# Forget logits of a hybrid decoder layer: sixteen split passes, or two rounds of four 32-column tiles on raw x

## The diff under test

The forget weights are multiplied by g_mix in float32 (one VectorE operation) and multiplied with raw x, straight from the ring slots, in full precision. The eight pieces go in two rounds of four: each of the four products of a round writes 8 rows at 0, 32, 64 and 96 of the bank, and the second round adds to the first. A round follows the last key pass of pieces 3 and 7. The slots of xT are given back only after its round as well. ScalarE copies three groups of rows instead of one, and C0 has three additions instead of one.

```diff
-            wf = early.enter_context(nc.sbuf_tensor("wf", [P, KT, ZLOW + NH], F32R))
+            wf = early.enter_context(nc.sbuf_tensor("wf", [P, KT, NH], F32))
...
                         sp.wait_ge(split, SPLITS[BEFORE[r]])
+                        if RING[BEFORE[r]][0] == "xT":
+                            sp.wait_ge(z_done, RING[BEFORE[r]][1] // 2 + 1)
...
-            act.wait_ge(z_done, 1)
-            nc.scalar.activation(fz[1], YB[ZLOW:ZLOW + NH, :], ACT.Copy).then_inc(z_low, 1)
+            act.wait_ge(z_done, 2)
+            for q, part_ in enumerate((fz[1], fz[2], s_low[0:NH, :])):
+                nc.scalar.activation(part_, YB[32 * (q + 1):32 * (q + 1) + NH, :], ACT.Copy).then_inc(z_low, 1)
...
                     nc.vector.tensor_tensor(fz[3], YB[0:NH, :], fz[1], ALU.add).then_inc(f_dve, 1)
-                    dve.wait_ge(f_dve, 1)
+                    for n, part_ in enumerate((fz[2], s_low[0:NH, :])):
+                        dve.wait_ge(z_low, n + 2)
+                        dve.wait_ge(f_dve, n + 1)
+                        nc.vector.tensor_tensor(fz[3], fz[3], part_, ALU.add).then_inc(f_dve, 1)
+                    dve.wait_ge(f_dve, 3)
...
-            pe.wait_ge(wf_lo, 1)
+
+
+            def forget_logits(n):
+
+                pe.wait_ge(wf_gained, 1)
+                for q in range(4):
+                    k = 4 * n + q
+                    last = nc.tensor.matmul(YB[32 * q:32 * q + NH, :], wf[:, k, :],
+                                            entry(RPOS[("xT", k // 2)])[:, (k % 2) * SEQ:(k % 2 + 1) * SEQ],
+                                            start=n == 0, stop=n == 1)
+                last.then_inc(z_done, 1)
+
             wh, wl = w_view(0, "F")
             for k in range(KT):
                 pe.wait_ge(split, X_PIECE[k])
-                nc.tensor.matmul(YB[0:ZLOW + NH, :], wf[:, k, :], x_l[:, k, :], start=k == 0, stop=False)
-                last = nc.tensor.matmul(YB[0:ZLOW + NH, :], wf[:, k, :], x_h[:, k, :], start=False, stop=k == KT - 1)
-                if k == KT - 1:
-                    last.then_inc(z_done, 1)
...
                 last = mm3(PJ[0][:, :], wh[:, k, :], wl[:, k, :], x_h[:, k, :], x_l[:, k, :], k == 0, k == KT - 1)
-            last.then_inc(used, 1)
+                if k == KT - 1:
+                    last.then_inc(used, 1)
+                if k % 4 == 3:
+                    forget_logits(k // 4)
```

More of the change, by code:

```diff
@@ L358, in hymba_layer @@
         CLOW, CPACK = 32, 48
-        ZLOW = 32
         def carried(t, d, hh):
@@ L467, in hymba_layer @@
         gf_landed, out_stored = sem("gf_landed"), sem("out_stored")
-        zeroed, sel_ready, wf_hi, wf_lo = sem("zeroed"), sem("sel_ready"), sem("wf_hi"), sem("wf_lo")
+        zeroed, sel_ready, wf_gained = sem("zeroed"), sem("sel_ready"), sem("wf_gained")
         xo_scaled, xo_hi, xo_lo = sem("xo_scaled"), sem("xo_hi"), sem("xo_lo")
@@ L664, in _ @@
         def _(pool):
-            for t in (wf, c_hl, q_h, q_l, qc):
+            for t in (c_hl, q_h, q_l, qc):
                 v = t[:, :, :].rearrange("p a b -> p (a b)") if len(t.shape) == 3 else t[:, :]
@@ L742, in _ @@
             act.wait_ge(vec_landed, 16)
-            act.wait_ge(zeroed, 1)
-            nc.scalar.activation(wf[:, :, 0:NH], vec[:, V_WF:V_WF + KT * NH].rearrange("p (k n) -> p k n", n=NH),
-                                 ACT.Copy).then_inc(wf_hi, 1)
             def round_xt(i):
@@ L837, in _ @@
                     b = vec[0:NH, V_B:V_B + 1]
-                    act.wait_ge(f_dve, 2)
+                    act.wait_ge(f_dve, 4)
                     nc.scalar.activation(fz[0], fz[3], ACT.Abs, bias=b).then_inc(f_act, 1)
@@ L844, in _ @@
                 elif kind == "C3":
-                    act.wait_ge(f_dve, 5)
-                    act.wait_ge(zeroed, 6)
+                    act.wait_ge(f_dve, 7)
+                    act.wait_ge(zeroed, 5)
                     nc.scalar.activation(c_hl[0:NH, :], fz[3], ACT.Copy).then_inc(c_hi, 1)
@@ L1088, in _ @@
         def _(dve):
[L1089 to L1092, removed]
+            dve.wait_ge(vec_landed, 16)
+            nc.vector.tensor_tensor(wf[:, :, :], vec[:, V_WF:V_WF + KT * NH].rearrange("p (k n) -> p k n", n=NH),
+                                    vec[:, V_MIX:V_MIX + KT].unsqueeze(2).to_broadcast([P, KT, NH]), ALU.mult)\
+              .then_inc(wf_gained, 1)
             def cut_xt(i):
@@ L1206, in _ @@
                     nc.vector.tensor_tensor(fz[3], YB[0:NH, :], fz[1], ALU.add).then_inc(f_dve, 1)
-                    dve.wait_ge(f_dve, 1)
+                    for n, part_ in enumerate((fz[2], s_low[0:NH, :])):
[3 more added lines that the diff above has]
+                    dve.wait_ge(f_dve, 3)
                     dve.wait_ge(r_row_ready, 1)
                     nc.vector.tensor_tensor(fz[3], fz[3], r_row[0:NH, 0:SEQ], ALU.mult).then_inc(f_dve, 1)
-                    dve.wait_ge(f_dve, 2)
+                    dve.wait_ge(f_dve, 4)
                     nc.vector.tensor_scalar(fz[2], fz[3], vec[0:NH, V_B:V_B + 1], 0.0, ALU.add, ALU.min)\
@@ L1214, in _ @@
                     dve.wait_ge(f_act, 3)
-                    dve.wait_ge(f_dve, 3)
+                    dve.wait_ge(f_dve, 5)
                     nc.vector.tensor_tensor(fz[2], fz[2], fz[0], ALU.subtract).then_inc(f_dve, 1)
-                    dve.wait_ge(f_dve, 4)
+                    dve.wait_ge(f_dve, 6)
                     nc.vector.tensor_tensor_scan(fz[3], ones_row, fz[2], 0.0, ALU.mult, ALU.add).then_inc(f_dve, 1)
@@ L1656, in unit @@
                     last.then_inc(pj_done, 1)
-            pe.wait_ge(zeroed, 2)
+            pe.wait_ge(zeroed, 1)
             for _ in range(16):
                 nc.tensor.matmul(PJ[1][:, :], c_hl[:, 0:P], c_hl[:, :], start=True, stop=True)
-            pe.wait_ge(wf_lo, 1)
+            def forget_logits(n):
[6 more added lines that the diff above has]
+                last.then_inc(z_done, 1)
             wh, wl = w_view(0, "F")
```

## The computation

```python
h = x
a = rmsnorm(h, g_mix)                       # x * r * g_mix, r = 1/rms of the token
proj = a @ w_in                             # q_f k_f v_f (512 each), f_logit (8), q_m k_m v_m
log_f = log_sigmoid(f_logit + b_forget)     # (8 heads, 512 tokens)
c = cumsum(log_f)                           # over the tokens
s = q.k / sqrt(64) + c[t] - c[s]            # causal, softmax, times v
...                                         # MoBA attention, projection, cross-attention, conv MLP, final norm
```

## Baseline

| what | value |
|---|---|
| time, median of 3 runs | 321.45 us (321.38 to 322.13) |
| span of the profiled execution, slowest core | 318.8 us |
| spans of the eight cores | 315.1 to 318.8 us |
| TensorE (PE) busy | 303.1 us, 95% |
| VectorE (DVE) busy | 197.2 us, 62% |
| ScalarE (ACT) busy | 168.5 us, 53% |
| granted TensorE clock, 6 to 180 us | 1.00 of full |
| chain that ended last | PE 77%, DMA 12%, DVE 6% |
| transfer of the core's own rows of x (h), in that chain | issued 14.18 us, landed 25.97 us |
| DMA share, 20 to 32 us | 1.01 |
| waits of PE for a DMA after 55 us | 1.0 us in all |
| waits of PE for DVE after 55 us | 2.2 us in all |

### One profiled run, no edit

How to read it: one execution, slowest core, us unless ns; L and a number is a source line. 1 busy time by engine, 2 the same in 40 slices (tenths; PEclk the granted TensorE clock), 3 DMA queues, 4 the chain that set the end, 5 groups by cost and what they waited for, 6 DMA issues and landing times.

```text
span 318.8 us, 5275 instructions; the slowest of 8 cores (315.1 to 318.8 us)
## 1 busy us (share of the span) xinstructions
PE 303.1 (95%) x1995; PEld 228.7 (72%) x1995; DVE 197.2 (62%) x398; ACT 168.5 (53%) x306; POOL 34.1 (11%) x53
## 2 busy tenths in 40 slices
PE   7699999999999999999999999999889999999981
PEld 6377388998877689999996685997446666566640
DVE  2544877845477747456779679876847776652025
ACT  3567356536543325245448664766649868742012
POOL 3003950010010103302300000000000000000000
PEclk9999999999999999999999999999999999999998
DMA  6999993532533290039995998999999999999931
GB/s 125 295 314 334 331 323 122 143 122 68 197 132 132 83 314 3 0 105 273 322 360 204 261 341 276 290 325 311 311 352 319 349 320 324 328 330 340 341 122 34
DMA packets 21574, 76.33 MB, mean 239 GB/s; under 512 B 2411, under 2 KB 2539, under 8 KB 21549
## 3 DMA queue, kind: packets, MB, share of 16 engines
q1 hardware_dynamic: 21469, 75.73, 73.6%
q0 software_dynamic: 80, 0.26, 0.3%
HBM read 75.72 MB, written 0.26 MB: 238 GB/s over the span
## 4 chain that ended last, share of the span: by engine, by line
PE 77%; DMA 12%; DVE 6%; ACT 2%; SPq 1%; issue 1%; ACTq 0%
PE bank L1525 20%; PE bank L1527 19%; PE bank L1526 19%; DMA more<-stream 6%; PE bank L1825 6%; PE bank L1558 5%; DMA h<-own 4%; PE bank L1569 3%; DMA raw<-stream 2%; DVE w_l L561 2%; PE bank L1631 2%; PE bank L1894 1%; PE bank L1599 1%; PE bank L1600 1%; ACT y_f L913 1%
## 5 line engine op out<-in xcount | busy, mean ns | idle before, releaser
L561 DVE TENSOR_TENSOR w_l<-raw,w_h 128x1024 fp32r<-128x1024 f32 x37 | 45.2, 1231 | 12.7 <-ACT w_h L555 12.7
L555 ACT ACTIVATE w_h<-raw 128x1024 fp32r<-128x1024 f32 x37 | 38.4, 1050 | 6.3 <-PE bank L1527 5.4
L1525 PE MATMUL bank<-w_h,a_l 128*66 128x512 f32 x94 | 38.7, 412 | 1.4 <-DVE a_l L1317 1.2
L1527 PE MATMUL bank<-w_h,a_h 128*66 128x512 f32 x94 | 37.0, 393 | 0.0
L1526 PE MATMUL bank<-w_l,a_h 128*66 128x512 f32 x94 | 37.0, 393 | 0.0
L1525 PE MATMUL bank<-w_h,x_l 128*128 128x256 f32 x128 | 36.8, 287 | 0.0
L1527 PE MATMUL bank<-w_h,x_h 128*128 128x256 f32 x128 | 35.9, 281 | 0.0
L1526 PE MATMUL bank<-w_l,x_h 128*128 128x256 f32 x128 | 35.9, 280 | 0.0
L561 DVE TENSOR_TENSOR w_l<-more,w_h 128x1024 fp32r<-128x1024 f32 x24 | 29.0, 1217 | 3.7 <-ACT w_h L555 3.7
L1525 PE MATMUL bank<-x_h,w_l 128*128 128x512 f32 x64 | 25.9, 404 | 0.0
L555 ACT ACTIVATE w_h<-more 128x1024 fp32r<-128x1024 f32 x24 | 24.8, 1051 | 1.9 <-PE bank L1527 1.9
(11 more groups left out here) (256 smaller groups left out, 656.3 us busy)
## 6 DMA issues: line engine op xcount, KB each, us to landing
raw<-stream SPq DMA_DIRECT2D x57, 512.0 KB, 9.5
more<-stream SPq DMA_DIRECT2D x47, 512.0 KB, 11.8
more_f<-stream SPq DMA_DIRECT2D x12, 512.0 KB, 13.1
more_m<-stream SPq DMA_DIRECT2D x10, 512.0 KB, 16.4
more_t<-stream SPq DMA_DIRECT2D x4, 512.0 KB, 7.8
k_s<-stream SPq DMA_DIRECT2D x4, 512.0 KB, 11.0
raw<-stream SPq DMA_DIRECT2D x6, 256.0 KB, 7.3
lg<-stream SPq DMA_DIRECT2D x3, 512.0 KB, 18.5
```

The costliest lines, as they stand in the source:

```text
L555: nc.scalar.activation(cut_slot(c)[0], entry(r), ACT.Copy).then_inc(rounded, 1)
L561: nc.vector.tensor_tensor(o_l, entry(r), o_h.bitcast(F32), ALU.subtract).then_inc(split, 1)
L1525: nc.tensor.matmul(o, sl, mh, start=start, stop=False)
L1527: return nc.tensor.matmul(o, sh, mh, start=False, stop=stop)
```

## Forecast, written ahead of the run

The prediction took TensorE to bound the kernel nearly throughout, except in the first 32 us. It added 1.4 us for VectorE's additions to 321.45 us and took back 0.3 us of DMA waits: 322.6 us, range 321.4 to 324.2 us.

## On the chip

Change in run time: +0.76%.

The changed kernel is slower: the ratio to the kernel before is 1.0076 (95% interval 1.0049 to 1.0103), with a median of all its runs of 325.4 us and a profiled execution of 322.54 us. Taken again beside other kernels, the same program gave 1.0056 (1.0028 to 1.0084). Some runs, in which the cores of one die ran for longer at a lower clock, are in the median but not in the ratios.

A forecast was written before the change was run, and what follows sets the result against it.

The forecast's parts named there:

- Slower, through VectorE's chain: Ahead of the first scores: two more additions on VectorE make them about 1.4 us later; chance of slower 0.60.
- Two terms: Additions on VectorE before the first scores, 1.4 us; waits for DMA late in the kernel, taking back some 0.3 us.
- Saving on TensorE lost: In the opening: 3.7 us of passes removed, second key tile only some 0.7 us earlier, all lost waiting for 1/rms.
- Four tiles side by side: In the opening's product rounds: if four column tiles run at once, about 0.9 us a round, 1.8 us for both.
- Slots back later, without harm: In the opening: the slots of xT come back about 1 us later, within the DMA's backlog.

## Afterwards

### Why the prediction was right in the main, and where it missed

**The main cause.** The change puts two more additions of 8 x 512 on VectorE into a chain in which every step waits for the one before, for its result or behind it in an engine's order: addition, multiplication by 1/rms, ScalarE's absolute value, exponential and logarithm, running sum, cut, first scores. The step from the first addition to the multiplication grew from 0.71 to 2.28 us, by 1.57 us, on every core, and the rest of the chain to the cut stayed at 8.46 us in the mean. With two such additions alone put into the kernel before, the time rose by a factor of 1.0035 (1.0009 to 1.0061) and the mean span by 1.57 us; with them left out of the changed kernel it was 0.9996 (0.9972 to 1.0019); with two of the three additions moved to idle time of VectorE it was 1.0013 (0.9985 to 1.0041). In the profile of that last kernel five cores had a granted clock of 0.91 or less between 8 and 20 us, against two in the changed kernel, so a lower clock in the opening is not the cause.

**Slower, through VectorE's chain: right.** The prediction said that TensorE's saving would be lost, and that the step on VectorE which adds up the parts of the logits would set the time. It gave 322.6 us, a factor of 1.0036; measured were 1.0076, and 1.0056 when the same kernel was taken again, so about 323 to 324 us. It is inside the predicted range (321.4 to 324.2 us), on its upper side.

**Two terms were mis-sized.** It priced the additions at 1.4 us, as two durations of 0.67 us with small gaps; they took 1.57 us, since the starts of the three additions lie 0.78 and 0.79 us apart, where addition and multiplication had lain 0.71 us apart. Why they lie 0.07 us further apart was not tried; with both additions left out, but one more semaphore wait between the addition and the multiplication, these two lay 0.76 to 0.77 us apart on all cores, so a part of it may be the waits. And it took 0.3 us back for waits on DMA late in the kernel, where slack was only supposed: from the first scores to the end it was 264.1 us before and 264.4 us after in the mean of the cores, so nothing was given back.

**A second way to the same delay was left out.** The prediction let only the first scores wait. But VectorE scales q right behind the multiplication, and TensorE waited for it for 0.71 to 1.02 us on all eight cores, where no core had waited before. On the slowest cores TensorE began its last pass ahead of the scores 23.40 us after the transposition of 1/rms (at 55.19 us), before 21.85 us (at 53.98 us). So it was late by about as much as the cut; had the cut come in time, the scores would still have come some 1 us later (an estimate: 55.19 + 0.12 - 31.79 = 23.52 us, against 22.52 us before). Moving the additions forward took away both. How much either costs without the other was not tried.

**Saving on TensorE lost: right, and smaller than expected.** It expected the second key tile 0.7 us earlier, and this lost in the wait for 1/rms. In the mean of the eight cores the tile started at 18.5 us against 19.0 before, and TensorE's idle time ahead of the transposition of 1/rms grew from 0.35 to 0.80 us; when the changed kernel was taken again it was 19.0 and 0.53 us. On the slowest core there was no gain at all (20.23 us, against 19.94 us on the slowest core before): TensorE waited 1.23 us for the seventh piece of x (released by VectorE at 17.66 us), as the DMA brings x at its own pace. With the additions left out, and all of TensorE's saving kept, the kernel was no faster than before (0.9996): what sixteen passes of 0.23 us had filled there turned into waiting.

**Four tiles side by side: right.** A round of eight passes took 0.98 us from its start to the next pass, where 0.9 us was expected. From the start of eight full-precision passes of 66 columns, which stand alone, to the next such group it was 3.48 us (32.37 to 35.85 us), so with four tiles a pass takes 3.6 times less. The Trainium skill, TensorE: Matmul & The Clock Gate, section "Why this matters for your kernels", states 2.38 times for three column tiles of 32 columns; the trace agrees in kind, and shows the four-tile case.

**Slots back later, without harm: right in effect, wrong in size.** It expected about 1 us; the core's own rows, from which the last part of 1/rms comes, were issued 1.8 us later in the mean of the cores (15.1 against 13.4 us). The 1/rms transposition began 0.2 us later in the mean (30.8 against 30.6 us), while it differs by 3 us from core to core in one run. With the slots given back as before (and the products reading the rounded x), the rows were issued at 13.6 us, the transposition still began at 30.8 us, and the ratio was 1.0045 (1.0020 to 1.0070), against 1.0056 and 1.0076 with them given back late. A cost of a tenth of a per cent can't be ruled out by these intervals; whether there is one stays open.

### What to carry to other kernels

Price an operation by where it stands, not by its size: two additions over 8 rows, 0.7% of VectorE's busy time (2 x 0.68 of 197.2 us), cost about their full 1.57 us at the end, because each link of a serial chain to the first scores waits for them, and sixteen passes of TensorE taken out of a stretch fed by DMA gave nothing. When a product is spread over tiles, the sums that put it together are the price; put all but the last of them where the engine waits anyway. Look for slack in the waits ahead of the stage that follows, and count on none further on unless a wait there is shown to shrink.

### What the runs showed of the hardware

**A small operation costs as much as a large one.** An addition of 8 x 512 took 0.67 to 0.68 us, and a multiplication over all 128 partitions with rows of the same length 0.67 to 0.68 us (the scaling of a key tile): for these operations of two inputs in float32 the elements in a row count, not the rows.

**The granted clock fell in the opening on some cores.** Core 2 of the changed kernel waited 1.89 us for x after 8.94 us, worked on from 10.83 us, and then had these windows (length, busy time of PE, PEld, DVE, ACT, POOL, granted clock, DMA share, GB/s), and this round of products:

```profile
10.00:12.00 2.00, 1.17 (x5) 0.82 (x6) 1.94 (x3) 1.90 (x3) 0.00 (x0) 1.00 0.99 268
12.00:14.00 2.00, 2.00 (x10) 1.12 (x12) 0.83 (x2) 0.28 (x1) 0.00 (x0) 0.57 1.04 348
14.00:16.00 2.00, 2.00 (x10) 0.31 (x10) 1.41 (x2) 1.44 (x3) 0.00 (x0) 0.58 0.99 354
16.00:18.00 2.00, 2.00 (x10) 1.46 (x10) 1.42 (x2) 2.00 (x3) 0.00 (x0) 1.00 1.06 285
```

```profile
13.95 1.88 PE L1672 MATMUL bank<-raw,wf 128*8 128x512 f32 x8
...
18.77 1.04 PE L1672 MATMUL bank<-raw,wf 128*8 128x512 f32 x8
```

Between 12 and 16 us the granted clock was 0.57 and 0.58, so most of the stretch was at 1.2 GHz (half), and the round took 1.88 us where the second one at 2.4 GHz took 1.04 us. This core's own rows were issued at 16.82 us, the latest of the eight. No core of the profiled kernel before shows it, but one core of that kernel with only the additions put in does, so it isn't the change's alone.

**An idle time of 2.27 us also went before a fall.** With the two additions left out, one core waited so long for 1/rms. The granted clock was 1.00 up to 32 us and 0.57 to 0.58 from 32 to 36 us, and its next eight passes took 5.34 us instead of 3.65 us. Not every wait of this kind goes before a fall: on the slowest core before, TensorE waited 1.73 us for x ahead of 10.42 us, and the clock stayed at 1.00 between 8 and 20 us. The lines with the two additions left out:

```profile
31.21 0.63 PE L1569 MATMUL bank<-cst,k_s 128*128 128x128 f32 x4 [2.27 <-DVE k_s L1122]
31.79 5.34 PE L1558 MATMUL bank<-raw,xot 128*66 128x512 f32 x8
```

**A table load moved behind a data wait.** The change took away ScalarE's first operation on the forget weights, and with it the place at which its table was loaded ahead of time (at 1.17 us). Now it stands behind the wait for the first piece of x: the piece was there at 4.12 us, and its rounding started at 5.42 us. Before, and after:

```profile
1.17 1.28 ACT L744 ACT_TABLE_LOAD   x1 [1.17 <-POOL wf L668]
...
4.12 1.28 ACT L753 ACT_TABLE_LOAD   x1 [4.12 <-DMA raw<-stream]
5.42 0.72 ACT L753 ACTIVATE x_h<-raw,vec 128x512 fp32r<-128x512 f32 x1
```

The Trainium skill, ScalarE: Activation LUTs, section "What ACT_TABLE_LOAD costs", states about 1283 ns for the load; the trace agrees with 1.28 us. Here it can't be told from no cost, as the second piece comes later still (ScalarE waited 1.51 us for it), and as the kernel with this load in its new place but without the two additions was no slower than before (0.9996). Where the first piece of data sets the pace it would be felt, which no run here tried.
